# When VectorE and ScalarE serve a slot: two units behind in C2 to WO, not four

## The chip, the cores and the metric

The kernel runs on all 8 cores of one Trainium2 chip. Core n works on the 128 tokens of block n // 2 and, in the output, on one half of the model's columns; the cores exchange nothing. The metric is the device time of the slowest core in microseconds.

## The reference

One decoder layer, one sequence of 512 tokens, model width 2048, float32 throughout:

```python
mod = jax.nn.silu(c) @ w_ada + b_ada                       # 2048 -> 6 * 2048 (adaLN)
h = _modulate(_rms_norm(x, norm1_g), shift1, scale1)
proj = h @ w_in                                            # rq rk rv rg dq dk dv iq ik iw
ro = _retention_chunkwise(xpos(rq), xpos(rk) * d ** -0.5, rv)     # 8 heads of 128
y_ret = jax.nn.silu(rg) * (_layer_norm_noaffine(ro) * ret_beta)
# indexer: 16 heads of 64 score every earlier key, 128 keys of 512 are kept
score = einsum('bqhs,bqh->bqs', relu(q_idx @ k_idx.T), w_idx)
y_dsa = attention over the kept keys (8 heads, 2 kv heads) * dsa_beta
x = x + gate1 * (concatenate([y_ret, y_dsa]) @ w_out)
h = _modulate(_rms_norm(x, norm2_g), shift2, scale2)
return x + gate2 * (jnp.square(jax.nn.relu(h @ w_mlp1)) @ w_mlp2)
```

## The kernel before, in words

**Units.** The weights of a core come as one stream, cut into 336 units of (mostly) 128 x 1024 float32. `PHASES` lists them: A (units 0 to 15, the keys rk), B1 to B4 (16 to 47: dk and ik, rv in two halves, dv and iw), C1 (48 to 63, iq), C2 (64 to 79, rq), C3 (80 to 95, rg), C4 (96 to 111, dq), WO (112 to 143), M1 (144 to 271), M2 (272 to 335). In A to C1 and in M1 and M2 a unit is split into a high and a low part (`split_hi` on ACT, `split_lo` on DVE), which PE multiplies separately. In C2 to WO (`whole(u)`) PE reads a unit as float32, straight from where it landed (`main_whole`, L943), and ACT and DVE do nothing to the weights.

**The ring.** Two units make a chunk of 1 MB. Between the chunks of weights stand 88 adaLN pieces of the same size (`STREAM`): piece i is multiplied with silu(c) and summed by one DVE instruction (`ada_piece`, L633), into one column of `mod`. `ISSUE` is the order in which SP's queue issues all 256 chunks; `ring_plan` gives each one of 8 places in SBUF. SP waits, in order, until the former owner of the place is read: for a chunk of weights on `used` (PE, after a unit), for a piece on `ada_read` (DVE). The chunks named in the prediction are numbered in this order: 129 to 168 are the weights of units 102 to 161 and the pieces 78 to 87; 134 is of units 108 and 109, 135 of 110 and 111, 162 to 167 of units 148 to 159 and 168 of units 160 and 161. Chunk 135 waits for the read of piece 78, chunk 162 for that of piece 87, chunk 168 for `used` of unit 145.

**Slots.** All other work hangs on `slot(u)`, which each of PE, ACT and DVE has for every unit. PE does slot u right behind unit u. ACT and DVE do it four units behind in their own order: ACT at unit u does slot u - 4; DVE at the chunk of units u and u + 1 does slots u - 4 and u - 3, then (if it splits) the low part, and then come the pieces that follow the chunk in `STREAM`. The engines wait for each other by semaphores alone.

**What the slots of C2 to WO hold.** Slots 67 to 74: two indexer heads each, PE makes the product (L1064), ACT the relu (L459), DVE adds it to the score (L696, L699). PE's n-th product waits for relu n - 2, ACT's relu n for the addition n - 1. Slots 76 to 106, even ones: a top-k round on DVE (L665, L666), the last with the mask. Slot 80: DVE rotates rq (L352 to L357). Slot 85: PE turns it (L886). Slots 87 to 104: retention; for a head PE makes the inner product (L1083), DVE multiplies it with the decay (L720), PE makes the output product (L1091), three slots behind the inner one, and DVE takes its statistics (L725, L727). The inner product of head 1 (slot 89) waits for the L720 of head 0, as they share a bank. Slots 97 and 105: DVE normalizes four heads (L737). Slots 96 and 98: a reciprocal for the gate (L761). Slot 106 (`GATE_AT`): DVE multiplies both halves of y with the gate (L766). Slot 108 (`YR_TURN_AT`): PE transposes y (L886), ACT and DVE copy it. Slot 112: dq is turned. Slots 114 to 125: the eight attention heads. Slots 135 and 143: x2, for which DVE waits until PE has done units 135 and 143.

Of the kernel before, what the change touches and what calls it, by code (L numbers as in the profile page):

```python
# [91 lines left out]
SPLIT = 4  # L92
# [3 lines left out]
def whole(u):  # L96

    return U_C2 <= u < U_M1
# [56 lines left out]
SLOT, LANDED, BEFORE = ring_plan()  # L155


def wo_place(i):

    if i < 2 * HEADS:  # L160
        return i // 2, i % 2
    return HEADS + i % HEADS, (i - 2 * HEADS) // HEADS
# [7 lines left out]
RQ_TURN_AT = U_C3 + 5  # L170
RET_AT = U_C3 + 7
GATE_AT = RET_AT + 2 * HEADS + 3
YR_TURN_AT = GATE_AT + 2
DQ_TURN_AT = U_WO
ROTATE_AT = [U_B1 + 1 + 2 * j_ for j_ in range(4)]
LOGITS_AT = [U_WO + 2 + 8 * hd_ // 7 for hd_ in range(HEADS)]
# [35 lines left out]
def build(nc, x_all, x_own, vecs, tables, rot_own, masks_in, stream, out):  # L212
# [126 lines left out]
    def blocks(a):  # L339
        return a.rearrange("p (b n) -> p b n", b=NB)  # L340
# [19 lines left out]
    with nc.Block() as block:  # L360
# [34 lines left out]
        def _(act):  # L395
            def copy(dst, src, done, **kw):
                act.activation(dst, src, ACT.Copy, **kw).then_inc(done, 1)  # L397

            def split_hi(u):
                v = split_no(u)  # L400
                need(act, hi_read, v - SPLIT + 1)
                need(act, lo_done, v // 2 - 1)
                act.wait_ge(raw_landed[SLOT[CHUNK_OF[u]]], LANDED[CHUNK_OF[u]])  # L403
                copy(w_hi[:, v % SPLIT, 0:unit_width(u)], unit_raw(u), hi_done)
# [5 lines left out]
            def h_high(kt):  # L410
                act.wait_ge(gain_ready, 2 * kt + 2)
                act.wait_ge(x_scaled, kt + 1)
                act.activation(h[:, :, HI, kt, :], x_in[:, :, LO, kt, :], ACT.Identity,  # L413
                               bias=mod[:, M_SH1 + kt:M_SH1 + kt + 1]).then_inc(h_hi, 1)

            def slot(u):
# [57 lines left out]
                if u == U_C4 - 1:  # L474
# [6 lines left out]
                    for i in range(2):  # L481
                        act.wait_ge(rg_exp, i + 1)
                        act.activation(gate_e[i], gate_e[i], ACT.Identity, bias=ones[:, 0:1]).then_inc(rg_one, 1)
                if u == YR_TURN_AT:
                    act.wait_ge(yr_turned, 1)
# [97 lines left out]
                square_x(kt)  # L583
            act.wait_ge(rstd1_spread, 1)
            copy(rstd1[:], bank[:, 6, :], rstd1_taken)
            for u in range(U_END):
                if u < U_B1:
                    h_high(u)
                if u >= SPLIT:
                    slot(u - SPLIT)  # L590
                if not whole(u):
                    split_hi(u)

# [18 lines left out]
        def _(dve):  # L612
            own = Steps(dve, dve_step)

            def split_lo(u):
                slot_, width = SLOT[CHUNK_OF[u]], 2 * unit_width(u)
                dve.wait_ge(hi_done, split_no(u) + 2)
                at_ = split_no(u) % SPLIT
                if unit_width(u) == 1024:
                    high = w_hi[:, at_:at_ + 2, :].rearrange("p s n -> p (s n)").bitcast(F32)  # L620
                    out_, in_ = w_lo[:, slot_, 0:width], raw[:, slot_, 0:width]
                else:
                    high = w_hi[:, at_:at_ + 2, 0:unit_width(u)].bitcast(F32)
                    out_, in_ = (t[:, slot_, 0:width].rearrange("p (s n) -> p s n", s=2) for t in (w_lo, raw))
                dve.tensor_tensor(out_, in_, high, ALU.subtract).then_inc(lo_done, 1)  # L625

            def ada_piece(i):

                slot_ = SLOT[ADA_CHUNK[i]]
                dve.wait_ge(raw_landed[slot_], LANDED[ADA_CHUNK[i]])  # L630
                if i == 0:
                    dve.wait_ge(c_ready, 4)
                dve.tensor_tensor_reduce(raw[:, slot_, :], raw[:, slot_, :], c_rows[:], 1.0, 0.0, ALU.mult, ALU.add,  # L633
                                         mod[:, ADA_COLS[i]:ADA_COLS[i] + 1]).then_inc(ada_read, 1)

            def take_gain1(kt):
                dve.wait_ge(ada_read, 2 * kt + 2)
                dve.scalar_tensor_tensor(gain1[:, kt:kt + 1], mod[:, M_SC1 + kt:M_SC1 + kt + 1], bias_sc1[:, kt:kt + 1],
                                         vec[:, V_N1 + kt:V_N1 + kt + 1], ALU.add, ALU.mult).then_inc(gain_ready, 1)
                col = M_SH1 + kt  # L640
                dve.tensor_tensor(mod[:, col:col + 1], mod[:, col:col + 1], vec[:, V_BIAS + col:V_BIAS + col + 1],
                                  ALU.add).then_inc(gain_ready, 1)
                if kt == 0:
                    dve.wait_ge(rstd1_taken, 1)
                dve.wait_ge(gain_ready, 2 * kt + 1)
                x_kt = x_in[:, :, LO, kt, :]
                dve.scalar_tensor_tensor(x_kt, x_kt, gain1[:, kt:kt + 1], blocks(rstd1[:]), ALU.mult, ALU.mult).then_inc(x_scaled, 1)  # L647

            def take_mod(g):
                col = M_SC2 + 8 * g  # L650
                dve.wait_ge(ada_read, col + 8)
                last = dve.tensor_tensor(mod[:, col:col + 8], mod[:, col:col + 8], vec[:, V_BIAS + col:V_BIAS + col + 8], ALU.add)
                if g == 1:
                    own.link(last)
                    last = dve.scalar_tensor_tensor(gain2[:], mod[:, M_SC2:M_SC2 + KT], 1.0, vec[:, V_N2:V_N2 + KT],
                                                    ALU.add, ALU.mult)
                last.then_inc(mod_taken, 1)

            def h_low(kt):
                dve.wait_ge(h_hi, kt + 1)  # L660
                dve.scalar_tensor_tensor(h[:, :, LO, kt, :], x_in[:, :, LO, kt, :], mod[:, M_SH1 + kt:M_SH1 + kt + 1],  # L661
                                         h[:, :, HI, kt, :].bitcast(F32), ALU.add, ALU.subtract).then_inc(h_ready, 1)
# [8 lines left out]
            def slot(u):  # L671
# [90 lines left out]
                if u == GATE_AT:  # L762
                    dve.wait_ge(gate_ready, 2)
                    for i in range(2):
                        dve.wait_ge(z_ready, 4 * i + 4)
                        dve.tensor_tensor(y_ret[i], y_ret[i], gate[i], ALU.mult).then_inc(yr_nat, 1)  # L766
                if u == YR_TURN_AT:
                    dve.wait_ge(yr_turned, 2)
# [64 lines left out]
            def add_x(kt):  # L833
                dve.wait_ge(x_squared, kt + 1)
                if kt == 0:
                    dve.tensor_copy(blocks(t1[:, 0, :]), x_in[:, :, HI, 0, :]).then_inc(x_added, 1)
                else:
                    dve.wait_ge(x_added, kt)
                    dve.tensor_tensor(blocks(t1[:, 0, :]), blocks(t1[:, 0, :]), x_in[:, :, HI, kt, :], ALU.add).then_inc(x_added, 1)

            for kt in range(KT):
                add_x(kt)
            for item in STREAM:
                if item[0] == "ada":
                    i = item[1]
                    ada_piece(i)
                    if i == 0:
                        dve.wait_ge(x_summed, 1)
                        dve.tensor_scalar(ms_x[:], bank[:, 6, 0:NB], 1.0 / D, EPS, ALU.mult, ALU.add).then_inc(ms1_ready, 1)
                    if i < EARLY:  # L850
                        if i % 2:
                            take_gain1(i // 2)
                        elif i % 4 == 2:
                            h_low(i // 2 - 1)
                    elif i % 8 == 7:
                        take_mod((i - EARLY) // 8)
                else:
                    u = item[1]
                    if u >= SPLIT:
                        slot(u - SPLIT)  # L860
                        slot(u - SPLIT + 1)
                    if not whole(u):
                        split_lo(u)
                    if u < U_B1:
                        h_low(u + 1)
# [8 lines left out]
        def _(pe):  # L874
# [157 lines left out]
            def slot(u):  # L1032
# [39 lines left out]
                if RET_AT <= u < RET_AT + 2 * HEADS + 2:  # L1072
# [13 lines left out]
                    elif odd and hd > 0:  # L1086
# [7 lines left out]
                        last.then_inc(o_done, 1)  # L1094
                if u == YR_TURN_AT:
                    for i in range(2):
# [202 lines left out]
```

## Time and profile before

| | |
|---|---|
| median of 3 runs | 866.63 us (866.6 to 878.34) |
| the profiled execution | 867.99 us |
| its span on the slowest core (7) | 866.0 us |
| spans of the eight cores | 859.2 to 866.0 us |
| PE, DVE, ACT busy | 784.8, 636.4, 367.8 us |
| DMA moved | 273.07 MB, mean 315 GB/s |

The span runs from the first to the last instruction of a core; the execution's own time is 2.0 us longer. Busy times overlap. All times in the text are microseconds from the start of the span, by this one profiled execution. PE's busy time comes from modelled ends of pipelined matmuls, so where a step of PE has to be costed, the distance from start to start is used. The granted clock is 1.0 at 2.4 GHz and 0.5 at 1.2 GHz.

### The profile page before, as it was taken

What the parts mean: (1) busy time and instruction counts of PE and PEld (TensorE: products, weight loads), DVE (VectorE), ACT (ScalarE), POOL (GpSimd) and SP (SyncE); (2) the same over time, 40 slices, a digit from 0 to 9 for tenths busy, and PEclk for the clock granted to TensorE, in tenths of its full rate; (3) what the DMA queues carried; (4) which work ended last, traced back from release to release, by engine and by line L of the source; (5) the groups of instructions that cost most, each with busy time, mean ns of one, the idle gap of its engine ahead of it and who ended that gap; (6) DMA issues with size and microseconds to landing.
All of it is one profiled execution on the core that took longest, in us unless ns stands there. A gap on an engine that the chain in (4) does not pass through costs nothing. (4 is left out here: it accounts for less than half of the span.)

```text
span 866.0 us, 8521 instructions; the slowest of 8 cores (859.2 to 866.0 us)
## 1 busy us (share of the span) xinstructions
PE 784.8 (91%) x3272; PEld 583.1 (67%) x3272; DVE 636.4 (73%) x634; ACT 367.8 (42%) x494; POOL 16.1 (2%) x12
## 2 busy tenths in 40 slices
PE   3488888899999999898899999979999999999997
PEld 2366667688888897334565466457877777778775
DVE  4799899599877668477568543377788888778776
ACT  5112212422222136221020343157877878876664
POOL 0100000000100000000011100000000000000000
PEclk8588777788999999999799999989999999999999
DMA  8999999979999899999986979969999999999994
GB/s 258 345 327 339 345 344 321 315 246 299 302 305 305 271 325 345 343 349 333 340 310 247 313 272 334 305 241 297 344 348 347 328 344 347 343 326 339 346 349 178
DMA packets 40168, 273.07 MB, mean 315 GB/s; under 512 B 4288, under 2 KB 4672, under 8 KB 8256
## 3 DMA queue, kind: packets, MB, share of 16 engines
q1 hardware_dynamic: 40128, 272.53, 92.7%
q8 instruction: 26, 0.43, 0.2%
q14 instruction: 14, 0.11, 0.1%
HBM read 271.99 MB, written 0.52 MB: 315 GB/s over the span
## 5 line engine op out<-in xcount | busy, mean ns | idle before, releaser
L625 DVE TENSOR_TENSOR w_lo<-raw,w_hi 128x2048 fp32r<-128x2048 f32 (+2 forms) x128 | 284.7, 2243 | 83.4 <-ACT w_hi L397 81.3
L397 ACT ACTIVATE w_hi<-raw 128x1024 fp32r<-128x1024 f32 (+2 forms) x256 | 254.2, 1037 | 158.2 <-PE bank L880 96.7
L633 DVE CUSTOM_DVE_ANT_0 raw<-raw,c_rows 128x2048 f32<-128x2048 f32 x88 | 200.6, 2288 | 59.1 <-DMA raw<-stream 59.0
L880 PE MATMUL bank<-h,w_hi 128*128 128x512 f32 x352 | 104.0, 460 | 26.7 <-DVE h L661 19.0
L880 PEld LDWEIGHTS bank<-h,w_hi 128*128 128x128 f32 x352 | 80.2, 231 | 49.2 <-DVE h L661 28.7
L880 PE MATMUL bank<-w_hi,h_hi_t 128*128 128x512 f32 x256 | 100.8, 394 | 0.5 <-issue 0.5
L880 PE MATMUL bank<-w_hi,h_lo_t 128*128 128x512 f32 x256 | 99.7, 389 | 0.0
L880 PE MATMUL bank<-w_hi,h 128*128 128x512 f32 (+1 forms) x448 | 93.5, 364 | 0.1
L943 PE MATMUL bank<-raw,h 128*128 128x512 f32 x192 | 92.1, 621 | 0.0
L880 PEld LDWEIGHTS bank<-w_hi,h 128*128 128x128 f32 x448 | 76.8, 191 | 13.3 <-issue 0.5
L883 PE MATMUL bank<-w_lo,h_hi_t 128*128 128x512 f32 x256 | 69.4, 393 | 7.0 <-DVE w_lo L625 7.0
L943 PEld LDWEIGHTS bank<-raw,h 128*128 128x128 f32 x192 | 35.3, 195 | 40.9 <-issue 39.9
L883 PEld LDWEIGHTS bank<-w_lo,h_hi_t 128*128 128x128 f32 x256 | 47.4, 188 | 19.9 <-DVE w_lo L625 10.4
L880 PEld LDWEIGHTS bank<-w_hi,h_hi_t 128*128 128x128 f32 x256 | 48.2, 188 | 10.7 <-issue 0.8
L880 PEld LDWEIGHTS bank<-w_hi,h_lo_t 128*128 128x128 f32 x256 | 48.2, 188 | 9.7
L880 PE MATMUL bank<-w_hi,mid_hi_t 128*128 128x512 f32 x128 | 50.0, 391 | 0.0
L880 PE MATMUL bank<-w_hi,mid_lo_t 128*128 128x512 f32 x128 | 49.9, 390 | 0.0
L883 PE MATMUL bank<-w_lo,h 128*128 128x512 f32 (+1 forms) x224 | 47.5, 360 | 1.4 <-DVE w_lo L625 1.4
L883 PE MATMUL bank<-h,w_lo 128*128 128x512 f32 x176 | 48.2, 432 | 0.0
L413 ACT ACTIVATE h<-x_in,mod 128x512 fp32r<-128x512 f32 x16 | 11.6, 724 | 86.1 <-DVE x_in L647 86.1
L883 PEld LDWEIGHTS bank<-h,w_lo 128*128 128x128 f32 x176 | 38.3, 217 | 7.8
L883 PEld LDWEIGHTS bank<-w_lo,h 128*128 128x128 f32 x224 | 37.9, 188 | 8.4 <-DVE w_lo L625 2.3
(145 smaller groups left out, 664.1 us busy)
## 6 DMA issues: line engine op xcount, KB each, us to landing
raw<-stream SPq DMA_DIRECT2D x248, 1024.0 KB, 12.0
x_in<-x_all SPq DMA_DIRECT2D x4, 1024.0 KB, 12.4
raw<-stream SPq DMA_DIRECT2D x4, 768.0 KB, 6.7
raw<-stream SPq DMA_DIRECT2D x4, 544.0 KB, 7.3
piece<-x_own SPq DMA_DIRECT2D x1, 1024.0 KB, 9.3
rot_all<-tables SPq DMA_DIRECT2D x1, 512.0 KB, 14.4
piece_more<-masks_in SPq DMA_DIRECT2D x1, 512.0 KB, 7.9
out<-out_t SPq DMA_DIRECT2D x2, 256.0 KB, 2.0
```

Source lines behind the costliest of these rows:

```text
L397: act.activation(dst, src, ACT.Copy, **kw).then_inc(done, 1)
L413: act.activation(h[:, :, HI, kt, :], x_in[:, :, LO, kt, :], ACT.Identity, bias=mod[:, M_SH1 + kt:M_SH1 + kt + 1]).then_inc(h_hi, 1)
L625: dve.tensor_tensor(out_, in_, high, ALU.subtract).then_inc(lo_done, 1)
L633: dve.tensor_tensor_reduce(raw[:, slot_, :], raw[:, slot_, :], c_rows[:], 1.0, 0.0, ALU.mult, ALU.add, mod[:, ADA_COLS[i]:ADA_COLS[i] + 1] ...
L880: last = pe.matmul(dst, a, b, start=start and n == 0, stop=False)
L883: return pe.matmul(dst, a, b, start=False, stop=stop)
L943: last = pe.matmul(bank[:, b, :], x, raw[:, slot_, first + 512 * i:first + 512 * i + 512], start=start, stop=stop)
```

## The change

ACT and DVE keep a count of the slots they have done, and do all slots that are `behind(u)` units back: two in C2 to WO, four elsewhere. `YR_TURN_AT` moves from unit 108 to unit 109. PE's order is otherwise the same.

```diff
+def behind(u):
+
+    return 2 if whole(u) else 4
...
-YR_TURN_AT = GATE_AT + 2
+YR_TURN_AT = GATE_AT + 3
...
+            slots_done = 0
             for u in range(U_END):
                 if u < U_B1:
                     h_high(u)
-                if u >= SPLIT:
-                    slot(u - SPLIT)
+                while slots_done < u + 1 - behind(u):
+                    slot(slots_done)
+                    slots_done += 1
                 if not whole(u):
                     split_hi(u)
...
+            slots_done = 0
             for item in STREAM:
...
                     u = item[1]
-                    if u >= SPLIT:
-                        slot(u - SPLIT)
-                        slot(u - SPLIT + 1)
+                    while slots_done < u + 2 - behind(u):
+                        slot(slots_done)
+                        slots_done += 1
                     if not whole(u):
                         split_lo(u)
```

## Rows read from the trace of the kernel before

**Rows 1.** The cores: span and mean granted TensorE clock.

```profile
core 7: 866.0 us, clock 0.931
```

**Rows 2.** Stretches: PE, PEld, DVE, ACT, POOL busy; clock, DMA share, GB/s.

```profile
347.00:424.00 77.00, 67.53 (x191) 30.13 (x190) 51.04 (x73) 15.24 (x27) 0.00 (x0) 0.94 1.00 342
424.00:565.00 141.00, 138.99 (x544) 79.01 (x542) 73.86 (x138) 34.98 (x82) 8.15 (x5) 0.98 0.87 300
565.00:580.00 15.00, 8.88 (x38) 7.20 (x37) 12.24 (x25) 9.26 (x19) 0.55 (x1) 0.77 0.59 227
580.00:815.60 235.60, 227.98 (x1033) 186.62 (x1034) 189.62 (x96) 183.61 (x208) 0.00 (x0) 1.00 0.98 335
```

**Rows 3.** Weight DMAs (L377) issued from 565 to 578 us.

```profile
L377 SPq DMA_DIRECT2D raw<-stream x2: 328/328/328, 565.2 to 577.9; - x2
...
DMA to landing us min/median/max: 4.9/6.9/8.9
```

**Rows 4.** Timeline, all engines, C2.

```profile
362.30 2.29 DVE L633 CUSTOM_DVE_ANT_0 raw<-raw,c_rows 128x2048 f32<-128x2048 f32 x1 [4.35 <-DMA raw<-stream]
...
365.74 1.12 PE L1064 MATMUL bank<-dkT,piece 64*128 64x512 f32 x2 [2.83 <-ACT piece L459]
```

**Rows 5.** PE at unit 86; L377 issues near 380, then at 386.6 us.

```profile
406.44 3.60 PE L943 MATMUL bank<-raw,h 128*128 128x512 f32 x8
...
L377 SPq DMA_DIRECT2D raw<-stream x2: 327/511/695, 379.8 to 380.2; - x2
...
DMA to landing us min/median/max: 12.7/14.0/15.3
...
DMA to landing us min/median/max: 16.0/16.0/16.0
```

**Rows 6.** Timeline of DVE, then PE, in C3.

```profile
408.96 2.29 DVE L633 CUSTOM_DVE_ANT_0 raw<-raw,c_rows 128x2048 f32<-128x2048 f32 x1
...
415.01 2.29 DVE L633 CUSTOM_DVE_ANT_0 raw<-raw,c_rows 128x2048 f32<-128x2048 f32 x1 [2.35 <-DMA raw<-stream]
...
418.74 0.69 DVE L720 SCALAR_TENSOR_TENSOR piece<-piece,bank 128x512 f32<-128x512 f32 x1
...
411.95 3.70 PE L943 MATMUL bank<-raw,h 128*128 128x512 f32 x8
...
419.48 3.78 PE L1083 MATMUL bank<-piece,rkT 64*128 64x128 f32 x16 [3.84 <-DVE piece L720]
423.19 3.78 PE L943 MATMUL bank<-raw,h 128*128 128x512 f32 x4
426.76 1.83 PE L1091 MATMUL bank<-rv,piece 128*128 128x128 f32 x8
...
430.24 2.05 PE L1083 MATMUL bank<-piece,rkT 64*128 64x128 f32 x16
432.22 1.98 PE L943 MATMUL bank<-raw,h 128*128 128x512 f32 x4
```

**Rows 7.** Core 0, timeline of PE.

```profile
400.02 0.63 PE L886 MATMUL bank<-ident,piece 128*128 128x128 f32 x4 [2.56 <-DVE piece L357]
...
403.35 5.97 PE L943 MATMUL bank<-raw,h 128*128 128x512 f32 x8
```

**Rows 8.** Timeline of DVE and PE at the turn of y.

```profile
480.07 1.29 DVE L766 TENSOR_TENSOR piece<-piece 128x512 f32<-128x512 f32 x2
...
480.81 1.26 PE L886 MATMUL bank<-ident,piece 128*128 128x128 f32 x8 [2.01 <-DVE piece L766]
```

**Rows 9.** Timeline of DVE in C4; L377's issue at 430.3 us.

```profile
453.91 2.28 DVE L633 CUSTOM_DVE_ANT_0 raw<-raw,c_rows 128x2048 f32<-128x2048 f32 x1
...
L377 SPq DMA_DIRECT2D raw<-stream x1: 328/328/328, 430.3 to 430.3; - x1
...
DMA to landing us min/median/max: 11.8/11.8/11.8
```

**Rows 10.** Timeline of DVE, late WO.

```profile
551.43 1.29 DVE L784 TENSOR_TENSOR x<-bank,piece 128x512 f32<-128x512 f32 x2 [7.99 <-PE bank L943]
```

## The prediction

> **What bounds the kernel now.** The cores come first: core 7 ends last, at 866.0 us [rows 1], the others up to 6.8 us earlier; all rows below are of core 7 unless another is named. Then the stretches [rows 2]. From 347 to 424 us (C2 and C3) the DMA engines are busy all the time, at 342 GB/s, so a chunk of 1,048,576 bytes takes 3.07 us, while PE works 67.5 of 77 us: weights and pieces set the pace, with PE beside them. From 424 to 565 us PE works 139.0 of 141.0 us and the DMA engines fall to 0.87: there PE alone sets the pace, and of its 2 idle us we shall see all at one place. Between WO and M1 the DMA engines are at 0.59, because the ring of eight is full while PE waits for the second norm; from 580 us on they are at 0.98. So the end hangs on one moment. Chunk 167 (counted from 0) is issued at 565.2 and lands 8.9 us later, at 574.1; chunk 168 must wait until PE has used the first pair of M1, is issued at 577.9 and lands 4.9 us later [rows 3]. From that issue to the end are 866.0 - 577.9 = 288.1 us, in which nothing is changed. What brings this issue forward brings the end forward, as long as chunk 167 is not late.
>
> **What the diff does.** On ACT nothing: in C2 to WO it splits no weights, so its program there is slots alone, in the same sequence; the one slot that passes a split (141) is empty. Cost 0, with no cover needed. On DVE the slots pass the adaLN pieces: each of the pieces 66 to 87 now stands two slots later (75 behind slot 87, it was 85; 78 behind 99, it was 97; 87 behind 135, it was 133). No instruction is added. On PE the eight transposes of y follow unit 109 instead of 108, and with them go four copies each on ACT and DVE.
>
> *C2.* DVE takes piece 68 at 362.30 us, as it lands, with the first score ready behind it; ACT waits for DVE, and PE's sixth indexer product waits 2.83 us for ACT [rows 4]. With slots 66 and 67 ahead of that piece the wait goes and PE is some 5 us earlier. It gives most of it back: the weights of unit 84 land at 380.2 + 15.3 = 395.5, those of unit 86 at 386.6 + 16.0 = 402.6 us, whatever PE does, and unit 86 now begins at 406.44 [rows 5]. The rotation of rq (slot 80), for which the turn ahead of unit 86 waits today, moves up two slots and is over before. So 406.4 - 402.6 = 3.8 us are left at unit 86.
>
> *C3.* Units 86 and 87 take 3.5 us [rows 5], head 0's inner product 432.22 - 430.24 = 2.0 as head 2's, units 88 and 89 3.7: PE would come to head 1's inner product at 411.8 us. That needs head 0's product with the decay (L720), which DVE now makes at 418.74, behind piece 75, which landed at 415.0 [rows 6]. In the new order it stands ahead of it, behind piece 74 (at 408.96 now, 2.3 us) and a top-k round (1.5): done at 413.4 at the latest. PE waits up to 1.6 us, where it waits 3.84 [rows 6]. After that long wait PE runs at half its clock: the inner product takes 423.19 - 419.48 = 3.7 us and not 2.0, unit 90 3.6 and not 1.8, and the output product 1.7, of which half is 0.85 [rows 6]. At the full clock: inner product to 415.4, unit 90, output product and unit 91 (1.8 + 0.9 + 1.8) to 419.9; the next L720, behind piece 75 and a round, is done at 415.0 + 2.3 + 1.5 + 0.7 = 419.5; inner product to 421.9. So unit 92 begins at 421.9 in place of 432.22 [rows 6]: 10.3 us gained in all since 347 us.
>
> *The clock, both ends.* The new order lets PE run into the weights: units 84 and 85 from 395.5 to 399.0, two turns of 0.6, then idle until 402.6, some 2.4 us. The nearest row is of core 0: after 2.56 us of idleness before its first turn its clock fell, and its next eight matmuls took 5.97 us where 3.60 is the full rate [rows 7, 5]. So this costs 0 to 2.4 us. I take 2.2: in the nearest row the clock fell, and the slowest of eight cores decides. Left are 8.1 us.
>
> *The turn of y.* PE stands 2.01 us before the transposes, for the gates (L766), which run from 480.07 behind piece 80 [rows 8]. Now that piece stands behind them and PE has one more unit (1.7 us) before the turn: 2.0 us gained. Next late here would be the copies for unit 112, which have two units to hide in, 3.4 us, in place of three.
>
> *The late reads.* A read frees a place in the ring, and SP's queue is in order, so every chunk behind it waits too. Piece 78 lands at 430.3 + 11.8 = 442.1 and is read at 453.91, because DVE stands in slot 97 until PE comes [rows 9]. Behind slot 99 it is read one pair of units later against PE, and so are the others. I walked the gates of chunks 129 to 168 with PE's new times. Three times the DMA engines run empty, before the chunks of units 110, 130 and 148; each start takes 4.9 in place of 3.07 us, a loss of 1.8, with 1 to 3 us of idleness before it. Example: piece 78 is read at 452 to 454, chunk 134 has landed at 454, so unit 110's weights land at 459, and PE wants them at 471. This was the smallest lead I met. The longest delay is piece 87's: it comes to stand behind slot 135, which waits for PE until 551.43 [rows 10], and chunks 162 to 167 stand behind it. On the new scale chunk 167 lands at 564 and chunk 168 is issued at 577.9 - 12.3 = 565.6. The spare is 565.6 + 4.9 - 3.07 - 564 = 3.4 us. So the reads cost 0, or up to 4 us if a few such stops more come. The Trainium skill ("TensorE: Matmul & The Clock Gate", on engine queue depths) has ACT and DVE strictly in order. This speaks against the change, since no landed piece can pass a slot that waits; piece 78's row agrees. With a queue that could pass, the spare would be some 6 us larger and the sum the same.
>
> **Sum.** 8.1 + 2.0 = 10.1 us, a span of 855.9. The profiled run took 867.99 us, 2.0 over its span and 1.4 over the median of 866.63. From the median: 856.5 us. With the clock full it is 854.3. The other cores have the same order and the same two places, so I let core 7 stand for them.
>
> **Rivals.**
>
> A, *the ring starves.* Later reads stop SP six times more than I walked, at 1.8 us each: chunk 167 lands at 575, 168 at 578 in place of 582.8, gain 4.4, 862 us. For it: a spare of only 3.4 us. Against: PE is far behind its weights in C4 and WO.
>
> B, *little is won early.* The weights pace C3 and L720 was late by the landing of piece 75 alone; only the turn's 2.0 us are won, 864.6 us. Against: in the trace its input is over by 411.95, when unit 88 begins [rows 6], and nothing but the order holds it.
>
> C, *slower: half clock through C3.* PE now waits for weights before units 84 and 86. If its clock stays at half until unit 92, eight units of 3.6, three inner products of 3.7, turns of 2.2 and an output product of 1.7 take 44 us from 395.5: unit 92 at 440, not 432.2. 7.5 lost, 2.0 won: 872 us. It decides once unit 92 begins after 434.2. For it: the clock did fall on two cores of these rows. Against: it came back while PE worked. The Trainium skill (the same page, the clock gate) says that the halved clock is the default and activity releases it; the granted clock of 0.77 between 565 and 580 us, where PE waits, agrees.
>
> D, the diff does nothing: so on ACT only.
>
> **Numbers.** Forecast 0.66, A 0.14, B 0.13, C 0.07. The range holds the forecast with both ends of the clock, a spread of about 0.3% (2.6 us), and A: 850.5 to 864. Two per cent, about what a measurement of this kernel tells from no change, is 17.3 us: faster than 849.3 needs more than the whole sum, 0.05; within, 0.92; slower than 884, 0.03.
>
> **What would show it.** The wait before the sixth indexer product gone; the turn of rq without a wait; the wait before head 1's inner product under 1.6 us; unit 92 at 422 to 424; no wait at the turn of y; pieces 77 to 87 read later against PE, with empty DMA engines in C4 and WO but no PE wait for weights; chunk 168 issued at 566 to 568 and 288 us from there to the end. I am wrong if chunk 167 lands after 168 could be issued, or if PE meets new waits between 424 and 565 us.

## The result, and the profile after

The changed kernel took 859.42 us (median of 5 runs, 856.59 to 882.81); its ratio to the kernel before is 0.990, 95% interval 0.985 to 0.994, so 9 us or 1.0% were gained. The long executions of either kernel, in which the cores of one die ran at a lower clock, are left out of this ratio and of every ratio below, and no ratio is given for e1 to e6 and e8, of which too few others were measured. On another chip, beside the experiments, the ratio was 0.984 (0.978 to 0.991). The forecast was 856.5 us, a gain of 10.1 us or 1.2%.

In the change's profiled execution core 1 ends last and the earliest core 9.8 us before it (core: span and mean granted clock; answers to [rows 1]):

```profile
core 1: 857.5 us, clock 0.937
```

The rows below are of core 1. Lines of the file have moved: L720 is now L727, L766 is L773, L886 is L894, L943 is L951, L633 is L640, L377 is L382. The stretches, with the columns of [rows 2]:

```profile
356.20:426.00 69.80, 69.02 (x218) 31.43 (x216) 50.44 (x76) 15.33 (x28) 0.00 (x0) 0.98 0.99 340
426.00:565.00 139.00, 133.71 (x529) 77.16 (x528) 78.48 (x147) 37.88 (x91) 6.73 (x6) 0.99 0.94 320
...
573.00:815.60 242.60, 234.34 (x1062) 191.56 (x1062) 194.89 (x99) 188.03 (x213) 0.00 (x0) 1.00 0.99 336
```

From unit 92 to the end of WO the DMA engines are busy 0.94 of the time (0.87 from 424 to 565 us before), and 0.99 behind. The two issues between 556 and 569.5 us, which are chunks 167 and 168 [rows 3]:

```profile
L382 SPq DMA_DIRECT2D raw<-stream x2: 328/328/328, 556.5 to 568.9; - x2
...
DMA to landing us min/median/max: 5.6/9.1/12.5
```

Chunk 167 lands at 556.5 + 12.5 = 569.0 and chunk 168 is issued at 568.9: the gap of 3.8 us is gone, but chunk 167 is not late. It lands 5.6 us after its issue, and from that issue to the end are 857.5 - 568.9 = 288.6 us, where they were 288.1.

The two longest waits that PE has left from 356 to 575 us (engine, line, for whom: us in total, times, longest); the first is for the second norm, between WO and M1, and took 5.3 us before too:

```profile
PE bank L894 <- DVE xn L816: 5.3, 1, 5.3
PE bank L1091 <- DVE piece L727: 0.8, 1, 0.8
```

The indexer's wait of 2.83 us [rows 4], those at the turn of rq and the 2.01 us at the turn of y [rows 8] are not there; 3.84 us before head 1's inner product [rows 6] have become 0.8. DVE, then PE, in C3:

```profile
411.31 2.29 DVE L640 CUSTOM_DVE_ANT_0 raw<-raw,c_rows 128x2048 f32<-128x2048 f32 x1 [1.95 <-DMA raw<-stream]
...
415.04 0.69 DVE L727 SCALAR_TENSOR_TENSOR piece<-piece,bank 128x512 f32<-128x512 f32 x1
...
417.43 2.29 DVE L640 CUSTOM_DVE_ANT_0 raw<-raw,c_rows 128x2048 f32<-128x2048 f32 x1 [1.70 <-DMA raw<-stream]
```

```profile
404.92 1.04 PE L894 MATMUL bank<-ident,piece 128*128 128x128 f32 x8
405.79 3.60 PE L951 MATMUL bank<-raw,h 128*128 128x512 f32 x8
...
415.78 2.05 PE L1091 MATMUL bank<-piece,rkT 64*128 64x128 f32 x16 [0.79 <-DVE piece L727]
417.76 3.57 PE L951 MATMUL bank<-raw,h 128*128 128x512 f32 x4
...
425.96 1.98 PE L951 MATMUL bank<-raw,h 128*128 128x512 f32 x4
```

Head 0's decay product (415.04) stands ahead of piece 75 (417.43, which landed then) and behind piece 74. PE turns rq without a wait, begins unit 86 at 405.79 and waits 0.79 us before head 1's inner product. Unit 90 at 417.76 runs at half the clock nevertheless. Unit 92 begins at 425.96. At the turn of y:

```profile
474.09 1.04 PE L894 MATMUL bank<-ident,piece 128*128 128x128 f32 x8
```

```profile
472.46 1.29 DVE L773 TENSOR_TENSOR piece<-piece 128x512 f32<-128x512 f32 x2
473.67 2.28 DVE L640 CUSTOM_DVE_ANT_0 raw<-raw,c_rows 128x2048 f32<-128x2048 f32 x1
```

The gates (472.46) now stand ahead of piece 80 (473.67) on DVE, and PE turns y at 474.09 without a wait.

**The eight cores together.** One core's moment of the span says little, since the cores come to unit 64 between 341.6 and 356.2 us in this execution (344.4 to 351.1 before). I split the span of each core at PE's first matmul of a unit and at the issue of chunk 168. Means of eight cores, in us; the kernels e1 to e11 are those of the next section:

| kernel | start of 64 | 64 to 86 | 86 to 92 | 92 to 100 | 100 to 112 | 112 to issue of 168 | 64 to issue of 168 | chunk 167 lands after that issue |
|---|---|---|---|---|---|---|---|---|
| before | 347.9 | 55.1 | 23.6 | 26.01 | 29.7 | 91.0 | 225.4 | -2.8 |
| changed | 348.0 | 51.1 | 20.0 | 26.01 | 26.44 | 90.9 | 214.4 | 0.1 |
| e1 turn only | 355.3 | 52.6 | 23.2 | 26.01 | 27.12 | 91.0 | 220.0 | -3.2 |
| e2 slots only | 354.1 | 49.8 | 19.0 | 26.01 | 27.49 | 91.1 | 213.3 | 0.3 |
| e3 two in C2, C3 | 355.3 | 51.0 | 18.9 | 27.66 | 27.50 | 91.7 | 216.7 | -3.5 |
| e4 two in C4, WO | 351.8 | 53.2 | 23.6 | 26.01 | 26.44 | 90.9 | 220.2 | 0.1 |
| e5 two in C3 | 347.3 | 54.1 | 20.8 | 26.96 | 27.30 | 90.9 | 219.9 | -2.4 |
| e6 two in C2 | 347.2 | 58.7 | 22.7 | 26.01 | 27.12 | 91.0 | 225.5 | -2.6 |
| e7 top-k moved | 350.1 | 53.4 | 18.1 | 26.01 | 26.44 | 91.0 | 214.9 | 0.7 |
| e8 PE delayed | 347.9 | 52.7 | 20.7 | 26.01 | 26.44 | 96.0 | 221.8 | 0.6 |
| e9 two to unit 98 | 355.5 | 49.7 | 18.2 | 26.01 | 28.2 | 90.7 | 212.8 | -2.2 |
| e10 changed again | 350.7 | 50.4 | 18.7 | 26.01 | 26.44 | 90.9 | 212.4 | -0.1 |
| e11 top-k again | 345.8 | 51.2 | 18.0 | 26.01 | 26.44 | 90.7 | 212.4 | 0.0 |

Before to changed: 11.0 us from unit 64 to the issue, 4.1 of it ahead of unit 86, 3.7 from 86 to 92, 3.2 from 100 to 112, nothing elsewhere. From the issue to the end it is 289.1 us before and 289.2 after. The slowest core gained only 8.5 us: core 1 of the changed kernel has a stretch of 212.7 us against 229.8 of core 7 before, but came to unit 64 8.2 us later, in a part in which the change leaves the order of all engines as it was.

Across the experiments only the stretches are compared and not the whole times, as these hang on the chip too. The part behind the issue of chunk 168 took 287 to 292 us before and after the change. On some cores of e1 to e4 and e9 to e11 its mean granted clock was 0.90 or 0.83, and it took 300 to 315 us; on the chip of e5 to e8 it took 290 to 297 us at the full clock.

### The profile page after: what moved, and what is told of

Same layout as the page of the kernel before. It is cut to its first block and busy times, and to the rows that moved or that the text cites. A ratio compares the mean times of both kernels' runs of the same rounds, so it can differ in the third digit from the quotient of the medians.

```text
span 857.5 us, 8522 instructions; the slowest of 8 cores (847.7 to 857.5 us)
## 1 busy us (share of the span) xinstructions
PE 778.4 (91%) x3272; PEld 580.5 (68%) x3272; DVE 637.0 (74%) x634; ACT 367.5 (43%) x494; POOL 14.3 (2%) x12
## 5 line engine op out<-in xcount | busy, mean ns | idle before, releaser
L640 DVE CUSTOM_DVE_ANT_0 raw<-raw,c_rows 128x2048 f32<-128x2048 f32 x88 | 201.2, 2296 | 33.8 <-DMA raw<-stream 33.6
L888 PE MATMUL bank<-h,w_hi 128*128 128x512 f32 x352 | 99.8, 445 | 32.7 <-DVE h L668 20.4
L888 PEld LDWEIGHTS bank<-h,w_hi 128*128 128x128 f32 x352 | 76.4, 221 | 55.2 <-DVE h L668 32.4
L888 PE MATMUL bank<-w_hi,h 128*128 128x512 f32 (+1 forms) x448 | 98.5, 378 | 0.0
L888 PEld LDWEIGHTS bank<-w_hi,h 128*128 128x128 f32 x448 | 81.2, 201 | 13.6
L951 PE MATMUL bank<-raw,h 128*128 128x512 f32 x192 | 90.2, 610 | 0.0
L951 PEld LDWEIGHTS bank<-raw,h 128*128 128x128 f32 x192 | 34.6, 191 | 40.2 <-issue 39.1
L891 PEld LDWEIGHTS bank<-w_lo,h_hi_t 128*128 128x128 f32 x256 | 47.4, 188 | 20.3 <-DVE w_lo L632 10.7
L891 PE MATMUL bank<-w_lo,h 128*128 128x512 f32 (+1 forms) x224 | 49.8, 373 | 1.4 <-DVE w_lo L632 1.4
L888 PE MATMUL bank<-w_hi,mid_lo_t 128*128 128x512 f32 x128 | 49.8, 389 | 0.0
L891 PE MATMUL bank<-h,w_lo 128*128 128x512 f32 x176 | 45.9, 417 | 0.0
L891 PEld LDWEIGHTS bank<-w_lo,h 128*128 128x128 f32 x224 | 39.8, 197 | 8.7 <-DVE w_lo L632 2.3
L891 PEld LDWEIGHTS bank<-h,w_lo 128*128 128x128 f32 x176 | 36.4, 207 | 7.4
```

Source lines behind the costliest of these rows:

```text
L888: last = pe.matmul(dst, a, b, start=start and n == 0, stop=False)
L891: return pe.matmul(dst, a, b, start=False, stop=stop)
L951: last = pe.matmul(bank[:, b, :], x, raw[:, slot_, first + 512 * i:first + 512 * i + 512], start=start, stop=stop)
```

## The experiments

The measure is the table's. It hangs on when a core comes to unit 64, as the weights go on landing meanwhile (a core at 355 us has them further ahead), so two further distances are used: from the landing of unit 86's weights to unit 86, and from the landing of piece 75 to unit 92.

**e1, the turn of y alone.** The kernel before with

```diff
-YR_TURN_AT = GATE_AT + 2
+YR_TURN_AT = GATE_AT + 3
```

> Lag four as before, y turned one slot later. The measure of all these runs is the stretch from the start of unit 64 to the issue of chunk 168, as a mean over the eight cores: 225.4 us before, 214.4 after. Theory T (the reads' order made the gain in C3, the turn's wait was 2.0 us on top): the gates still end behind piece 80, at 481.4, and PE comes to the turn 1.7 us later than before, so 0.3 us of the wait are left: 1.7 us gained, stretch 223 to 224, ratio to before 0.998. Rival B (only the turn's wait was won, the rest of the 11 us is chance between runs): the stretch falls like that of the full change, to 217 or below.

Units 100 to 112 took 27.12 us on every core, where they took 28.84 on four and 30.53 on four others before (core 4 of e1: who was waited for):

```profile
PE bank L886 <- DVE piece L766: 0.3, 1, 0.3
```

So 0.3 us of the wait are left, as theory T had it. The stretch was 220.0 and not 223 to 224, as six of its cores came to unit 64 7 to 12 us later than the mean of before, and found the weights of unit 86 nearer (landed 47.7 us behind unit 64 on average, where it was 50.7). But unit 86 still began 4.3 to 5.4 us behind its weights and unit 92 13.1 to 16.4 us behind piece 75, as before (3.3 to 5.3 and 13.1 to 17.4). Nothing was won in C3, which speaks against B, though the 5.4 us below the kernel before show how far the stretch moves with the arrival at unit 64.

**e2, the slots alone.** The changed kernel with `YR_TURN_AT = GATE_AT + 2`.

> Lag two, y turned at slot 108 as before. T: piece 80 stands behind the gates, so PE meets them at most 0.6 us before their end: stretch 214.5 to 215.5, ratio 0.989 to 0.990. If the later turn is what matters: the wait of 2.0 us is back and the stretch is 216.5 or more.

100 to 112 is 27.49 us, 1.05 over the changed kernel, with this wait on core 1:

```profile
PE bank L894 <- DVE piece L773: 0.7, 1, 0.7
```

The early gain is all there (49.8 and 19.0). The stretch, 213.3, is below the range given and even below that of the changed kernel, again with cores that came late to unit 64 (354.1 on average). Each of the two edits alone leaves a rest at the turn, 0.7 us without the slots and 1.05 without the later turn, which is more than the 0.6 said; the slots carry the gain.

**e3 and e4, the two halves.**

```diff
-    return 2 if whole(u) else 4
+    return 2 if U_C2 <= u < U_C4 else 4      # e3
+    return 2 if U_C4 <= u < U_M1 else 4      # e4
```

> Lag two for units 64 to 95 only, lag four from unit 96 on, y turned at slot 109. T: all of the early gain stays, the gates stand behind piece 80 again but PE comes a unit later: stretch 214.5 to 216, and since pieces 78 to 87 are read earlier, chunk 167 lands 3 us or more before chunk 168 is issued, where in the full change the two fall together. Rival A (late reads held the full change back): the stretch or the time behind it is 2 us or more shorter than in the full change, 212 or below. Ratio by T 0.988 to 0.991, by A 0.985.

> Lag four in C2 and C3, lag two for units 96 to 143, y turned at slot 109. T: nothing is won before unit 92, only the wait at the turn: stretch 222.5 to 224, ratio 0.997. If the retention heads of C4 also waited for late slots: 219 or below.

e4 won nothing ahead of unit 92 (23.6 from 86 to 92) and all of the turn (26.44) where e1 has 27.12; its stretch is below the range given, by what is told under e1 (weights of unit 86 at 48.5 us behind unit 64). e3 has the early gain, and chunk 167 lands 3.5 us ahead of the issue of 168. The end did not come sooner for it: on its two cores with the full clock behind that issue, 6 and 7, the rest took 288.9 and 289.1 us, as in the kernel before and the changed one. So A gets nothing from it. But the stretch missed its range, 216.7. Some 2 us of that mean are the clock: it was granted at 0.81 on cores 0 and 1 until 393 us, where 64 to 86 took 54.4 in place of 49.6 us, and on cores 2 and 3 from 536 us on, where 112 to the issue took 94.4. The other part is a cost that no theory had: 92 to 100 took 27.66 us on average and up to 30.2. DVE and PE of its core 7:

```profile
434.15 0.69 DVE L727 SCALAR_TENSOR_TENSOR piece<-piece,bank 128x512 f32<-128x512 f32 x1
...
439.57 2.29 DVE L640 CUSTOM_DVE_ANT_0 raw<-raw,c_rows 128x2048 f32<-128x2048 f32 x1 [4.73 <-DMA raw<-stream]
```

```profile
443.74 1.13 PE L1099 MATMUL bank<-rv,piece 128*128 128x128 f32 x8 [1.95 <-DVE bn L732]
```

DVE is idle 4.73 us until piece 77 lands at 439.57, while slots 94 and 95 stand behind that piece, and PE waits 1.95 us for their statistics. Cores 1, 3 and 5 wait 2.0 to 2.5 us at the same place. The step from lag two back to four puts the landing of a piece ahead of slots that PE already needs. It is the fault of the old order in small: piece 77 stood there before too, but PE came later.

**e5 and e6, C3 alone and C2 alone** (`U_C3 <= u < U_C4`, and `U_C2 <= u < U_C3`).

> Lag two for units 80 to 95 alone, y turned at slot 109. Measured by the stretches of PE, mean of eight cores. Unit 64 to 86: 55.1 us before, 53.2 and 52.6 in the two kernels with lag four there, 51.1, 49.8 and 51.0 in the three with lag two; 86 to 92: 23.6, 23.6 and 23.2 against 19.95, 19.0 and 18.85. Theory T: the rotation of rq and head 0's decay product are in C3, so 86 to 92 falls to 19 to 20 and 64 to 86 to 51 to 52.5 (the wait before the sixth indexer product stays). The rival, that lag two in C2 is needed to bring PE early to C3: 86 to 92 stays above 22.

> Lag two for units 64 to 79 alone, y turned at slot 109. T: the indexer's wait goes, but the weights and the rotation of rq hold unit 86, and head 0's decay product stays behind piece 75: 64 to 86 is 52 to 54.5, 86 to 92 stays at 23 to 25, so from 64 to 92 less than 2 us are won against lag four (77.2, mean over three kernels). The rival (C2 made the gain): 64 to 92 at 72 or below.

C3 alone: unit 86 begins 0 to 1.7 us behind its weights, unit 92 6.5 to 10.6 us behind piece 75, the same as in the changed kernel (0 to 1.8, 6.6 to 10.5); 86 to 92 is 20.8, a little over the range, 64 to 86 54.1, over it, as these weights landed 53.7 us after unit 64 on this chip. 92 to 100 is 26.96 because four cores have the wait of e3 before the output product, 1.3 to 2.1 us. C2 alone: unit 86 begins 4.4 to 5.6 us behind its weights and unit 92 13.1 to 16.4 behind piece 75, as before the change, and the 58.7 us are no gain at all, which also missed my range. Its weights landed as late as in e5, so the two are compared from there: from the landing of unit 86's weights to unit 92 it takes 27.6 us (28.1 before and in e1), and e5 takes 21.1 (20.3 in the changed kernel). Its core 2 (who was waited for):

```profile
PE bank L894 <- DVE piece L362: 5.7, 2, 4.4
PE bank L1091 <- DVE piece L727: 2.5, 1, 2.5
```

What PE wins in C2 it spends in waits for weights, at the turn of rq and before head 1. The gain is C3's.

**e7, the wait that was left.** The changed kernel, with DVE's top-k rounds in slots 77, 79, ... behind the retention work of the slot:

```diff
-                if TOPK_AT <= u < TOPK_END and (u - TOPK_AT) % 2 == 0:
-                    topk_round((u - TOPK_AT) // 2)
                 if RET_AT <= u < RET_AT + 2 * HEADS + 2:
...
+                if TOPK_AT <= u < TOPK_END and (u - TOPK_AT) % 2 == 1:
+                    topk_round((u - TOPK_AT) // 2)
```

> The changed kernel, and the top-k rounds of DVE moved from slots 76, 78, ... to 77, 79, ... and behind the retention work of their slot. In the changed kernel PE still waits 0.8 to 1.8 us before head 1's inner product on the cores where it is early, for a decay product that stands behind a round of 1.5 us. T: that wait falls by up to 1.5 us and with it the half clock behind it: 86 to 92 at 17.6 to 18.6 us as a mean (19.95 in the changed kernel), all else as there; 1 to 2 us faster than the changed kernel, ratio to before 0.985 to 0.990. If the wait is set by the landing of piece 74 alone, 86 to 92 stays at 19 to 20.

86 to 92 fell to 18.1 us, on seven of eight cores within 0.5 of 17.62, the least that any core showed. On core 7:

```profile
407.94 2.05 PE L1091 MATMUL bank<-piece,rkT 64*128 64x128 f32 x16 [0.21 <-DVE piece L725]
```

The ratio to before was 0.986 (0.975 to 0.997). But the stretch, 214.9, is no shorter than the 214.4 of the changed kernel, as unit 86 waited for weights here on most cores (64 to 86 is 53.4).

**e8, PE delayed.** Behind unit 120 on PE:

```diff
+                if u == U_WO + 8:
+                    for _ in range(6):
+                        pe.matmul(bank[:, 7, :], ident[:], dkT[:, 0, :], start=True, stop=True)
```

> The changed kernel with six matmuls of 128 x 512 float32 more, behind unit 120 on PE, into a bank that nothing reads (0.86 us each, 5.2 us). T (PE alone sets the pace from unit 92 to the issue of chunk 168, and the rest hangs on that issue): unit 112 to the issue of chunk 168 grows from 90.9 to 96.1 us, the stretch behind it stays at 288 to 290 us where the clock is full, and chunk 167 lands some 4 us before the issue of 168, not with it. The rival (the DMA engines have become the bound, since 167 and 168 fall together in the changed kernel): the stretch behind the issue shrinks by 3 us or more, as the weights run ahead meanwhile.

112 to the issue grew by 5.1 us, to 96.0, and the stretch behind it was 293.8 us: not the 288 to 290 said, but as on the same chip without the delay (294.4 in e7, 293.7 in e5), so the rival's 3 us are not there either: PE sets this pace, and the end hangs on that issue. But chunk 167 still landed 0.6 us behind the issue of 168, not 4 us ahead. So my picture of the spare was wrong. Chunks 162 to 167 stand behind the read of piece 87, this behind slot 135, and that behind PE; both ends of the distance move with PE, and a delay of PE ahead of slot 135, as this one, does not open it.

**e9, lag two to unit 98.** `U_C2 <= u < U_C4 + 2`.

> Lag two for units 64 to 97, lag four behind them, y turned at slot 109. It differs from the kernel with lag two for units 64 to 95 in one thing: DVE does slots 94 and 95 ahead of piece 77. There PE took 27.7 us from unit 92 to 100 on average, 1.7 more than the 26.01 of every other kernel. Theory T: DVE stood at piece 77, which had not landed, with retention slots ready behind it, so here 92 to 100 is 26.0 on all cores; 100 to 112 is 27.1, as the gates stand behind piece 80; and chunk 167 lands 2.5 to 4 us before chunk 168 is issued, where it lands 0.1 us behind it in the changed kernel. Since that issue waits for PE alone, the stretch behind it stays as in the other kernels on the same chip, and the kernel is 0.5 to 1 us slower than the changed one, not faster. Rival A (late reads cost the end): it is 2 us or more faster.

92 to 100 is 26.01 us on all cores, which confirms the reading of e3. 100 to 112 was 28.0 on seven cores and 29.7 on one, not 27.1. On its core 0, from 430 us on, PE waited for

```profile
PE bank L1091 <- DVE piece L727: 0.8, 1, 0.8
```

and 0.3 us at the turn, as in e1. The 0.8 us before an inner product stand on all eight cores; e3 has 0.6 us of it on four cores. The step back from two to four now puts piece 78 ahead of slots 98 and 99. The piece had landed (447.8 us on core 0, read at 451.07), but its reading takes 2.3 us, and slot 98 has a reciprocal of 3.35 us, ahead of the decay product in slot 99 that PE's next head needs; no experiment takes these two apart. Chunk 167 lands 2.2 us ahead, a little less than said. The stretch behind the issue took 301 to 303 us on its cores, and 300 to 302 on the four cores of e10 with the same mean clock of 0.90, where 167 lands with 168: the earlier landing brought nothing. The ratio to before, 0.991 (0.986 to 0.996), is not better than the changed kernel's (0.984, below): the late reads cost nothing that this can show, and A falls. The intervals overlap, so the 0.5 to 1 us by which it was said to be slower can't be told.

**e10 and e11, side by side.** The changed kernel and e7's kernel again.

> The changed kernel itself, on the same chip as its rivals. T: ratio to before 0.986 to 0.992; unit 64 to 92 at 69 to 73 us, 86 to 92 at 19 to 20.5, 92 to 100 at 26.0, 100 to 112 at 26.4.

> The kernel with the top-k rounds one slot later and behind the retention work, beside the changed kernel on one chip. T: 86 to 92 at 17.7 to 18.6 us on all cores, 1 to 2 us below the changed kernel, and the ratio to before 0.001 to 0.003 below its ratio. If the stretch from 64 to 86 or the chance of a half clock outweighs it, the two ratios do not differ.

Ratios 0.984 (0.978 to 0.991) and 0.988 (0.984 to 0.991): no difference, where 0.001 to 0.003 in favour of e11 were said. 86 to 92 is 18.0 against 18.7, but 64 to 92 is 69.2 against 69.1, because PE is held before unit 86 by the weights, and there e11's cores waited longer. I don't claim a kernel better than the changed one.

## Why the prediction was right or wrong, by its steps

The mechanism was the forecast one: an order on DVE that made PE wait. What failed is the size of one term, the turn of y (2.0 us said, 3.2 measured as the mean of the cores), and the last step, from core 7 to the kernel: the mean of the eight cores moved by 10.8 us, the slowest core by 8.5. That the kernel's 9 us lie near the 10.1 said is in part luck, as these two errors have opposite signs.

- *ACT nothing, PE as before, DVE two slots later.* Right.
- *C2 given back to the weights, rq's turn ahead of need.* Right: on core 1 unit 86 begins 0.8 us behind its weights, on five others as they land, on core 0 1.8 us behind; 3.3 to 5.3 before. The weights of unit 86 landed 50.7 us behind unit 64 before and after, as a mean, so they do not hang on PE. e5 and e6 show that C3's order makes this and C2's alone does not.
- *Head 1's inner product.* Up to 1.6 us of wait said. Cores 0 and 4 had none; on cores 1, 5, 7, 6, 2 and 3 it was 0.8, 1.4, 1.4, 1.8, 1.9 and 2.1 us, so the bound was too low by up to 0.5. e7 shows what held it: with the top-k round behind the decay product no core of e7 waited there more than 0.3 us.
- *Unit 92.* 421.9, or 424 with the half clock, was 6.9 to 9.1 us behind piece 75's landing (415.0). Measured 6.6 to 10.5. Of the two terms taken together, from the landing of unit 86's weights to unit 92, core 7 needed 3.9 + 25.8 = 29.7 us before and the forecast was 21.5; the mean of the cores went from 28.1 to 20.3. 8.1 said, 7.8 measured. That is in part luck: core 7 stood 1.6 us above the mean of the cores before, and the forecast, with the half clock taken as if on every core, 1.2 us above it after.
- *The clock, 0 to 2.4 us.* The half clock came on four cores and not on the others. Core 4 was the case I had described, idle until the weights of unit 86 came:

```profile
400.00 5.40 PE L951 MATMUL bank<-raw,h 128*128 128x512 f32 x8 [1.90 <-DMA raw<-stream]
```

  5.40 us for eight matmuls, 1.8 over the full rate. On cores 1, 5 and 6 it came later, about unit 90, behind the wait before head 1. The half clock lasted 3.4 us on cores 1, 4 and 5, which costs 1.7 us, and 6.8 us on core 6, which costs 3.4: above the 2.4 said. The place was right for one core of four.
- *The turn of y, 2.0 us.* This term was too small. It read only the wait of core 7. 100 to 112 went from 28.84 to 26.44 us where the clock stayed, 2.4 us, and from 30.53 on cores 0, 1, 3 and 4, where it fell to half after the same wait: 4.1 us. The mean is 3.2.
- *Late reads, covered with 3.4 us to spare.* Covered, but the spare was mis-sized. Piece 78 is read at 455.03, on a core that began C2 8.2 us later than core 7 before:

```profile
455.03 3.03 DVE L640 CUSTOM_DVE_ANT_0 raw<-raw,c_rows 128x2048 f32<-128x2048 f32 x1
```

  No unit of C4 and WO waited for weights on any core. The smallest lead was 5.1 to 8.3 us by core, at units 96, 116 or 140, where 12 us at unit 110 had been called the smallest. Of the three times that the DMA engines were to run empty before chunk 168, one came on five cores (before unit 110, 0.2 to 2.5 us) and a short one on a sixth (before unit 134). Chunk 167 was to land 1.6 us ahead of the issue of 168 and lands 0.1 behind it, as a mean. Between chunk 167's landing and the last moment that costs nothing 568.9 + 5.6 - 3.07 - 569.0 = 2.4 us were left on core 1; by the 4.9 us that the forecast counted it is 1.7. e8 shows that a delay of PE ahead of slot 135 leaves it as it is (chunk 167 lands 0.6 us behind the issue of 168 in e8 and in e7).
- *"I let core 7 stand for them."* This step failed. Core 7 had the longest stretch of the eight before (229.8 against a mean of 225.4) and was last for that. With its waits gone it was no longer last, and the kernel's time became that of the core which comes latest out of the part ahead. So the mean of the cores moved by 10.8 us and the slowest by 8.5.
- *Rivals.* A: chunk 167 is 3.5 and 2.2 us ahead in e3 and e9, and the part behind it is not shorter. B: e2 has the early gain with the turn unmoved, e1 has none of it with the turn moved. C: it needed a half clock from unit 84 to 92; in the changed kernel it never lasted over 7 us, and no core had unit 92 over 77.0 us behind unit 64, where the mean of before is 78.8.

What stays open: why cores come to unit 64 between 341.6 and 356.2 us in one execution, and which waits of PE the clock answers with its half level.

## What to carry to other kernels

In an order written out by hand, an instruction that waits for a landing should not stand ahead of work whose consumer is already waiting; what it costs can be read as the distance from that landing to the consumer's next step, here 13 to 17 us against 7 to 10. Cost a wait with the clock that it may halve, on every core and not on the slowest alone. And when the slowest core is slow by waits that a change removes, another core with other delays becomes the measure.

## What the hardware showed that I had not expected

In one execution the clock stayed full on four cores after the wait of 2.0 us before the turn of y and fell to half on four after the same wait (28.84 against 30.53 us for the same units). In the changed kernel it fell after waits of 0.8, 1.4 and 1.8 us before head 1's inner product (cores 1, 5 and 6) and not after waits of 1.4, 1.9 and 2.1 us (cores 7, 2 and 3). Behind the issue of chunk 168 the mean granted clock was 1.0, 0.90 or 0.83 by die and execution, and the same instructions took some 288, 302 and 315 us. The mean of 0.90 is made of two parts: on core 2 of e2 the clock was granted at 0.81 from 612 to 770 us and at 1.00 from 771 to 860 us.
